# Two-layer hybrid trunk: groups 8 and 9 of the gated layers as a fifth pair of the seven-product form

**Trace summary.** The page is one execution under the profiler, slowest core; times in us unless marked ns, Lnnn a source line. Parts: engine busy times, 40 slices in busy tenths (PEclk is TensorE's granted clock), DMA queues, the critical chain, the costliest instruction groups (busy, mean ns, idle before and its releaser), DMA issues.

```text
span 2029.0 us, 25118 instructions
## 1 busy us (share of the span) xinstructions
PE 1986.2 (98%) x10329; PEld 1691.4 (83%) x10329; DVE 1082.9 (53%) x1495; ACT 630.3 (31%) x782; POOL 901.0 (44%) x598
## 2 busy tenths in 40 slices
PE   8999999999999999999999999999999999999997
PEld 7888888988878888888988888898988988888886
DVE  2556572554255566573555656363544663477545
ACT  3333332343332333322333332232222223233320
POOL 4554364622214535464455546443433344454533
PEclk9999999999999999999999999999999999999999
DMA  6232323321104231322423132231221104323221
GB/s 230 90 112 89 105 84 104 103 69 42 63 22 145 83 104 63 125 96 91 146 82 105 63 125 92 95 119 48 69 78 63 47 24 138 125 84 109 92 90 42
DMA packets 135138, 185.46 MB, mean 91 GB/s; under 512 B 3168, under 2 KB 119024, under 8 KB 135024
## 3 DMA queue, kind: packets, MB, share of 16 engines
q1 hardware_dynamic: 134864, 183.59, 27.2%
q10 hardware_dynamic: 160, 0.26, 0.1%
HBM read 181.48 MB, written 2.10 MB: 90 GB/s over the span
## 4 chain that ended last, share of the span: by engine, by line
PE 92%; DVE 4%; POOL 3%; ACT 1%; issue 0%; DMA 0%; SPq 0%; DVEq 0%; ACTq 0%
PE psum L1373 28%; PE psum L1374 28%; PE psum L1375 27%; PE psum L1633 3%; POOL w_lo L663 2%; PE psum L1578 2%; PE psum L1609 1%; PE psum L1394 1%; PE psum L1593 1%; DVE x L1047 0%; ACT w_hi L725 0%; DVE x L1207 0%; PE psum L1661 0%; PE psum L1671 0%; DMA raw<-in_ffn_w 0%
## 5 line engine op out<-in xcount | busy, mean ns | idle before, releaser
L663 POOL TENSOR_TENSOR w_lo<-raw,w_hi 128x512 fp32r<-128x512 f32 x524 | 846.2, 1648 | 964.0 <-ACT w_hi L725 939.5
L1373 PE MATMUL psum<-xt_hi,w_hi 128*128 128x512 f32 (+1 forms) x1824 | 679.4, 372 | 11.9 <-DVE xt_lo L946 7.5
L1374 PE MATMUL psum<-xt_lo,w_hi 128*128 128x512 f32 (+1 forms) x1824 | 674.3, 370 | 0.0
L1375 PE MATMUL psum<-xt_hi,w_lo 128*128 128x512 f32 (+1 forms) x1824 | 674.0, 369 | 0.0
L1373 PEld LDWEIGHTS psum<-xt_hi,w_hi 128*128 128x128 f32 x1824 | 347.2, 190 | 76.4 <-issue 11.2
L1375 PEld LDWEIGHTS psum<-xt_hi,w_lo 128*128 128x128 f32 x1824 | 347.0, 190 | 57.5
L1374 PEld LDWEIGHTS psum<-xt_lo,w_hi 128*128 128x128 f32 x1824 | 347.3, 190 | 55.7
L725 ACT ACTIVATE w_hi<-raw 128x2048 fp32r<-128x2048 f32 x133 | 253.6, 1910 | 308.5 <-PE psum L1375 307.8
L1007 DVE SCALAR_TENSOR_TENSOR x<-psum,x 128x512 f32<-128x512 f32 x224 | 145.4, 683 | 129.4 <-PE psum L1375 125.6
L739 ACT ACTIVATE gate<-psum 128x512 f32<-128x512 f32 x88 | 52.5, 598 | 309.8 <-PE psum L1375 309.8
L1047 DVE SCALAR_TENSOR_TENSOR x<-psum,x 128x512 f32<-128x512 f32 x128 | 86.2, 687 | 111.3 <-PE psum L1375 111.0
(11 more groups left out here) (151 smaller groups left out, 2252.3 us busy)
## 6 DMA issues: line engine op xcount, KB each, us to landing
raw<-in_ffn_w SPq DMA_DIRECT2D x116, 1024.0 KB, 5.4
raw_odd<-in_ffn_w SPq DMA_DIRECT2D x16, 1024.0 KB, 5.1
raw<-in_hgrn_w_in SPq DMA_DIRECT2D x16, 1024.0 KB, 5.4
raw<-in_attn_w_in SPq DMA_DIRECT2D x9, 1024.0 KB, 5.4
raw<-in_attn_w_out SPq DMA_DIRECT2D x4, 1024.0 KB, 5.0
raw<-in_hgrn_w_out SPq DMA_DIRECT2D x4, 1024.0 KB, 4.8
lng<-in_ln_g SPq DMA_DIRECT2D x6, 512.0 KB, 4.2
lnb<-in_ln_b SPq DMA_DIRECT2D x6, 512.0 KB, 5.3
```

The lines of the kernel that those rows point to most:

```text
L663: op = pool.tensor_tensor(w_lo[:, slot_of[s], cols], raw[:, slot_of[s], cols], w_hi[:, slot_of[s], cols].bitcast(F32), ALU.subtract)
L1373: pe.matmul(out_, w[0], xs[0], start=first, stop=False)
L1374: pe.matmul(out_, w[0], xs[1], start=False, stop=False)
L1375: return pe.matmul(out_, w[1], xs[0], start=False, stop=last)
```

**Timings so far.**

| what | value |
|---|---|
| median of three runs | 2031.14 us (2031.06 to 2031.51) |
| the profiled execution | 2030.7 us, span 2029.0 us |
| granted TensorE clock | 0.994 of full speed |
| PE busy | 1986.2 us, 98% of the span, 10329 matmuls and turns |
| DVE / POOL / ACT busy | 1082.9 / 901.0 / 630.3 us |
| chain that ended last | PE 92%, DVE 4%, POOL 3%, ACT 1% |

**Reference program.**

```python
def swiglu(x, w1, w3, w2):
    return (jax.nn.silu(x @ w1) * (x @ w3)) @ w2

for l in range(2):                    # D_MODEL 1024, D_FF 2816
    h = swiglu(x, ffn_w1[l, 0], ffn_w3[l, 0], ffn_w2[l, 0])
    x = layer_norm(DEEPNORM_ALPHA * x + 0.5 * h, ln_g[l, 0], ln_b[l, 0])
    h = hybrid_attention(x, ...) if l % 2 == 0 else hgrn2(x, ...)
    x = layer_norm(DEEPNORM_ALPHA * x + h, ln_g[l, 1], ln_b[l, 1])
    h = swiglu(x, ffn_w1[l, 1], ffn_w3[l, 1], ffn_w2[l, 1])
    x = layer_norm(DEEPNORM_ALPHA * x + 0.5 * h, ln_g[l, 2], ln_b[l, 2])
```

**Modification.** Groups 8 and 9 become pair 4 (NP from 4 to 5). Its products run in another order, P1, P6, P5, P7, P4, P2, P3; P1 and P6 go from PSUM to the kept tiles by ScalarE and are combined into x a second time, P5 and P7 are added by VectorE, and P4, P2 and P3 stay in PSUM, where the downs of group 10 for the same pieces accumulate onto them. Tiles end in the order 2, 3, 0, 1, and the next phase begins with the half that ends first. B21 and B22 of the last pair are split into the places of S1, S2, S3 and A22. In pair 0, ScalarE takes the slab s0+5 (w3 of group 2) ahead of A12, S1 and B11. The old `down`, `last_downs`, `hid_high` and `hid_low` go. The core of the diff:

```diff
-NP = 4
-UPS = 2 * NG - 1
-FFN_RING = UPS + 4
+NP = 5
+UPS = 2 * NG
+FFN_RING = UPS + 1
+LAST_PRODUCTS = ["P1", "P6", "P5", "P7", "P4", "P2", "P3"]
+LAST_FFN_BANKS = [bank[i] for i in (2, 0, 3, 1, 4, 6, 5, 7)]
...
 # ScalarE
+            def keep_last(f, name, b0, kept, weight):
+                act.wait_ge(kept_combined, 2 * N_COMBINED * f + N_COMBINED)
+                for t in range(2):
+                    act.wait_ge(product_done, product_count(f, NP - 1, name, t))
+                    act.activation(kept[:, t, :], bank[b0 + t][:], ACT.Copy, scale=weight / ALPHA).then_inc(last_kept, 1)
...
-                    for p in range(NP):
+                    for p in range(NP - 1):
+                        if p == 0:
+                            high(s0 + 4 * p + 5)
                         left_high(fi, p, "A12")
                         left_high(fi, p, "S1")
                         right_high(n, fi, p, "B11")
-                        high(s0 + 4 * p + 5)
+                        if p:
+                            high(s0 + 4 * p + 5)
...
+                    left_high(fi, p, "A12")
+                    left_high(fi, p, "S1")
+                    right_high(n, fi, p, "B11")
+                    left_high(fi, p, "S2")
+                    right_high(n, fi, p, "T2")
+                    high(s0 + UPS - 1)
+                    for name in ("S3", "S4", "A22"):
+                        left_high(fi, p, name)
+                    gates(G0 + NG - 1)
+                    keep_last(fi, "P1", 4, kept1, weight)
+                    right_high(n, fi, p, "T1")
+                    keep_last(fi, "P6", 6, kept6, weight)
+                    right_high(n, fi, p, "T3")
                     high(s0 + UPS)
...
+                    right_high(n, fi, p, "T4")
                     if n < last_phase:
                         high(s0 + FFN_RING)
+                    right_high(n, fi, p, "B21")
+                    right_high(n, fi, p, "B22")
+                    if n < last_phase:
                         high(s0 + FFN_RING + 1)
...
 # VectorE
-                    hiddens(G0 + NG - 2)
-                    add_product(fi, NP - 1, "P4", 4, [(1, 0)], weight)
-                    for k in range(8):
-                        add_piece(K0, k, weight, bank[4:8])
-                    hid_low(hid_odd, H0 + 1)
+                    hiddens(G0 + 2 * p + 1)
+                    for name in ("S1", "S3", "S2"):
+                        left_sum(fi, p, name)
+                    left_low(fi, p, "A12")
+                    left_sum(fi, p, "S4")
+                    add_product(fi, p - 1, "P4", 4, [(1, 0)], weight)
+                    for name in ("T3", "T1", "T2"):
+                        if name == "T2":
+                            right_low(n, fi, p, "B11")
+                        right_sum(n, fi, p, name)
+                    left_low(fi, p, "S1")
+                    left_low(fi, p, "S2")
+                    right_low(n, fi, p, "T2")
+                    for name in ("S3", "S4", "A22"):
+                        left_low(fi, p, name)
+                    right_low(n, fi, p, "T1")
+                    right_low(n, fi, p, "T3")
+                    right_sum(n, fi, p, "T4")
+                    combine_kept(fi, last_kept, 4 * fi + 4)
                     hiddens(G0 + NG - 1)
...
+                    right_low(n, fi, p, "T4")
+                    add_product(fi, p, "P5", 4, [(0, 1), (1, 1)], weight)
+                    right_low(n, fi, p, "B21")
+                    add_product(fi, p, "P7", 6, [(1, 0), (1, 1)], weight)
+                    right_low(n, fi, p, "B22")
+                    last_down_and_norm(n, K0, weight)
...
 # TensorE
-                    up(s0 + UPS - 1, G, up1_done, gate_done, 0)
-                    pe.wait_ge(product_added, N_ADDED * NP * (fi + 1))
-                    down(s0 + UPS, K0, H0)
-                    up(s0 + UPS + 1, G, up3_done, hid_done, 2)
-                    last_downs(n, s0 + UPS + 2, K0 + 1, H0 + 2)
+                    up(s - 2, G, up1_done, gate_done, 0)
+                    product(n, fi, p, "P1", 4, added(p - 1, "P4"))
+                    product(n, fi, p, "P6", 6, added(p - 1, "P3"))
+                    up(s - 1, G, up3_done, hid_done, 2)
+                    product(n, fi, p, "P5", 4, (last_kept, 4 * fi + 1, 4 * fi + 2))
+                    product(n, fi, p, "P7", 6, (last_kept, 4 * fi + 3, 4 * fi + 4))
+                    product(n, fi, p, "P4", 2, (hid_done, 2 * G + 1, 2 * G + 2), last=False)
+                    pe.wait_ge(gate_done, 2 * G + 2)
+                    for i in range(2):
+                        last_down(s, H0, i, 0, False)
+                        last_down(s, H0, i, 1, True)
+                    product(n, fi, p, "P2", 4, added(p, "P5", 2), last=False)
+                    product(n, fi, p, "P3", 6, added(p, "P7", 2), last=False)
+                    for i in (2, 3):
+                        if n < last_phase:
+                            turn(n + 1, i - 2)
+                        last_down(s, H0, i, 0, False)
+                        last_down(s, H0, i, 1, False)
```

More of the change, by code:

```diff
@@ L72 @@
 RIGHT_HALF = {RIGHT[name]: i % 2 for i, name in enumerate(PRODUCTS)}
-LEFT_SLOT = {name: i for i, name in enumerate(["A11", "A12", "S1", "S2", "S3", "S4", "A22"])}
+LAST_RIGHT_HALF = {RIGHT[name]: i % 2 for i, name in enumerate(LAST_PRODUCTS)}
+LEFT_SLOT = {name: i for i, name in enumerate(["A11", "A12", "S1", "S2", "S3", "A22", "S4"])}
 LEFT_SUMS = ["S1", "S3", "S2", "S4"]
@@ L77 @@
 RIGHT_ORDER = ["B21", "B11", "T2", "T1", "T3", "B22", "T4"]
+LAST_RIGHT_ORDER = ["B11", "T2", "T1", "T3", "T4", "B21", "B22"]
 ADDED = {"P1": 0, "P2": 2, "P6": 4, "P5": 6, "P7": 10, "P3": 14, "P4": 16}
-N_ADDED = 18
+LAST_ADDED = {"P5": 0, "P7": 4}
+N_PAIR_ADDED, N_ADDED = 18, 18 * (NP - 1) + 8
+N_COMBINED = 10
 def layout(phases):
@@ L212, in build_trunk @@
             for i in range(FFN_RING):
-                slot_of[s0 + i] = free[i] if i < RING else free[1 - i % 2] if i < UPS else free[(i + 1 - UPS) % RING - 2]
+                slot_of[s0 + i] = free[i] if i < RING else free[1 - i % 2]
+            free = [free[0], free[2], free[1]]
         else:
@@ L306, in build_trunk, with last_h @@
         sig_pos, sig_neg = gate, hid
-        def last_h(part, j):
-            return part[:, 2 * j:2 * j + 2, T // 2:T]
+        def last_h(part, j, first=False):
+            return part[:, 2 * j:2 * j + 2, 0:T // 2] if first else part[:, 2 * j:2 * j + 2, T // 2:T]
         neg_max = sb("neg_max", [P, 3, 4])
@@ L446, in build_trunk @@
                 last_raw[slot] = lo_ready, s + 1
[L447 to L451, removed]
+                if name is None and i < UPS:
+                    last_w[slot] = (up3_done if i % 2 else up1_done, 2 * (NG * f + i // 2) + 2)
+                elif name is None or name[0] == "down":
                     downs += 1
-                elif name is None or name[0] == "down":
-                    last_w[slot] = y_done, 8 * (downs + 1)
-                    downs += name is not None
+                    last_w[slot] = y_done, 8 * downs
                 else:
@@ L473, in left_source, with right_parts, right_source @@
                     "S3": hid[:, :, second], "S4": hid_odd[:, :, first]}[name]
-        def right_parts(n, name):
-            cols = slice(RIGHT_HALF[name] * SLAB // 2, (RIGHT_HALF[name] + 1) * SLAB // 2)
+        def right_parts(n, p, name):
+            if p == NP - 1 and name in ("B21", "B22"):
+                k = 2 * (name == "B22")
+                return [part[:, k:k + 2].rearrange("p k j t -> p (k j t)").rearrange("p (c n) -> p c n", c=2)
+                        for part in (a_hi, a_lo)]
+            half = (RIGHT_HALF if p < NP - 1 else LAST_RIGHT_HALF)[name]
+            cols = slice(half * SLAB // 2, (half + 1) * SLAB // 2)
             return [part[:, spare_slot[n], cols].rearrange("p (c n) -> p c n", c=2) for part in (w_hi, w_lo)]
-        def right_source(n, name):
-            if name in ("T1", "T3"):
-                return right_sums[:, name == "T1"].rearrange("p (c n) -> p c n", c=2)
+        def right_source(n, p, name):
+            if name in ("T1", "T3") or (name == "T4" and p == NP - 1):
+                return right_sums[:, name != "T3"].rearrange("p (c n) -> p c n", c=2)
             slab, half = {"B11": (0, 0), "B12": (0, 1), "B21": (1, 0), "B22": (1, 1), "T2": (0, 0), "T4": (1, 0)}[name]
@@ L488, in right_free @@
         def right_free(f, p, name):
-            at = PRODUCTS.index(RIGHT_USER[name])
+            order = PRODUCTS if p < NP - 1 else LAST_PRODUCTS
+            at = order.index(RIGHT_USER[name])
+            if p == NP - 1 and at >= 5:
+                return product_done, product_count(f, p, ("P7", "P4")[at - 5])
             if at >= 2:
-                return product_done, product_count(f, p, PRODUCTS[at - 2])
+                return product_done, product_count(f, p, order[at - 2])
             if p:
@@ L497, in build_trunk, with tiles_after, turn_bank @@
```

(139 more changed lines are left out.)

108 lines of the change are left out of this document (45 added, 63 removed).

**Effect.** New time over old: 1.0034, so close to no change.

The changed kernel takes 2038.49 us (median of 11 runs, 2033.94 to 2039.04) against 2031.06 us before (11 runs): ratio 1.0034, 95% interval 1.0025 to 1.0043. It is slower by 0.34%, some 7 us, where 2021.5 us had been forecast. The profiled execution took 2038.49 us with a span of 2036.7 us. Eight of the eleven runs took 2037.6 to 2039.0 us at a mean granted clock of 0.989 to 0.991, three took 2033.9 to 2034.8 us at 0.992 to 0.993; these three, too, are slower than the kernel before.

The account below looks back on a forecast made before the run. TensorE was taken to bound the gated layers; some 17.5 us removed, less some 2 us a layer (8 us in all) given back through VectorE's added work, gave a forecast of 2021.5 us, within 2015 to 2027.5.

Parts of the forecast that it names:

- 12 matmuls per layer go, 11 us in all: Gated layers: the fifth pair needs 84 matmuls instead of 96, saving 2.75 us a layer, 11 us in four.
- rounding the second up slab of pair 0 earlier gives 4.2 us: Pair 0 of each gated layer: earlier rounding removes TensorE's wait for the low half, 4.2 us in four places.
- a wait of 2.6 us for VectorE's sums: Ahead of the last downs, put in the gated layers: the wait has no counterpart after the change, saving 2.6 us.
- The three savings of the forecast: Gated layers: 11 us of matmuls, 4.2 us of low-half waits, 2.6 us of waits for sums; together some 17.5 us.
- VectorE finishes the combining near 341 us: End of a gated layer: VectorE ends the second combining as the last up ends, T4 nearly on time, 0 to 1 us lost.
- The strongest way to the other side: Layer ends: VectorE's low halves take twice as long beside GpSimd, last products wait, 5 us or more per layer lost; 2037 us.
- the first tile's turn waits about 1.4 us in each layer: End of a gated layer: VectorE is free for the first tile's norm about 1.4 us after its downs; the turn waits about as long.

**Why the prediction was wrong.**

The forecast was 2021.5 us and faster; the change made the kernel slower, by 0.34%.

**The main cause.** In the last pair VectorE has become the engine that sets the end of a gated layer. From 311 to 371 us it was busy 27.5 us before and 56.9 us after. Ten additions of a second combining stand in its queue ahead of the hidden values of group 10, and they take 10.7 us: the four that run while GpSimd makes the low half of the last down slab take 1.7 us each, the six behind them 0.6. ScalarE rounds T4 behind those hidden values, so T4's low half comes at 349.5 us; the product P4 waits 2.7 us for it, and the granted clock falls to its lower level (0.57 on the mean from 350 to 354 us), which costs 1.7 us more. With what the turns wait, each of the first three layers loses about 5.7 us and the fourth 4.4 us, against 2.75 us of matmuls saved. With the ten additions left out the kernel took 2027.25 us against 2029.81 for the kernel before; with all ten kept and GpSimd's work beside them cut to a quarter it took 2026.76 us; in both, P4 does not wait.

**That 12 matmuls per layer go, 11 us in all: right, and hidden.** 48 fewer ran. With the second combining left out and the sums of P5 and P7 cut to 32 columns the kernel took 2020.29 us against 2030.87 for the kernel before.

**That rounding the second up slab of pair 0 earlier gives 4.2 us: right.** Alone, in the kernel before, it took 2025.67 us against 2029.81, and the wait is gone from the trace.

**That a wait of 2.6 us for VectorE's sums goes with the old downs: wrong.** It was read from a list for the whole span by a shared line, and put down to the gated layers; all three waits stand in the second mixer and are unchanged. Their times in the trace of the kernel before would have shown it. (The three savings of the forecast also add up to 17.8 us, not the 17.5 it gives.)

**That VectorE finishes the combining near 341 us, so that P4 loses 0 to 1 us: the step that failed.** It finished at 344.8 us, and P4 waited 2.7 us. The queue was priced at 1.2 us for a half slab (1024 columns) and 0.65 us for a piece (512 columns or an addition), with nothing beside it. At these prices its 13 pieces, 8 half slabs and ten additions, counted from 311.2 us, end at 335.8 us; what fills the time to 341 the forecast does not say. Measured, four low halves ahead of the additions took some 4 us longer beside GpSimd, and the ten additions took 1.07 us each on average, up to 1.78, because GpSimd works beside them; with GpSimd's work cut to a quarter, 0.74. An operand that comes 0 to 1 us late by such a count is on an edge: VectorE had no gap from 331.9 to 346.1 us to absorb the 4 us. The Trainium skill, "SBUF — State Buffer", section "Who interferes with whom", says that a VectorE instruction with two SBUF inputs contends with a GpSimd instruction that reads SBUF, and that one with at most one SBUF input, outside the modes that use two ports, does not. The trace agrees: additions from SBUF slowed to up to 1.78 us, while sums with one input from PSUM kept to 0.62 us apiece at 349.4 to 351.8 us, with GpSimd running from 350.1.

**The strongest way to the other side, low halves at twice their time beside GpSimd with 5 us or more lost per layer and 2037 us, came near in the number and half in the mechanism.** All that is slower had been given a chance of 0.06. Low halves beside GpSimd did run at about twice their time or more (1.78 us instead of 0.69, 2.22 instead of 1.22; some 4 us in all), and the additions, which this way did not name, lost about as much again (10.7 us instead of 6.5). But of the last products P4 alone waited, and it did not wait where only the additions were relieved.

**What a wait costs was taken as its own length.** Ahead of P4 the fall of the clock added more than half of it again (1.68 us on 2.73).

**That the first tile's turn waits about 1.4 us in each layer: near in the number, by luck.** TensorE lost 0.55 us at the first turn and 0.77 us at the second, 1.3 us together, and in three layers, since the fourth has no turn behind it. The first wait was that short because P4's wait had already made TensorE late: with P4 freed it grew to 2.0 us, and with the additions put behind T4 it grew to 3.5 us, a 5.6 us wait ahead of P2 was added, and the kernel took 2064.66 us. Moving the additions did not help, since VectorE's work did not fit behind T4 either.

What stays open: 1.4 us of the 7.7 us between the two profiled spans came from the first 20 us, where the clock rose 3 us later in the profile after (matmuls of 256 columns start 0.21 us apart until 19.2 us instead of 16.0). The other runs' profiles scatter between 16.9 and 17.7, so it was taken as chance; it was not tried. No run kept all of the change's work and put GpSimd's slab at another time, or rounded T4 ahead of group 10's hidden values, so whether the fifth pair can be made to pay is not shown. Nor did a run relieve the low halves ahead of the additions.

**What to carry to other kernels.**

A form with fewer matmuls moves work to the engines that make its sums, and at the end of a stage, where no more matmuls stand between the products to cover them, it has to fit there: add up the helper engine's queue from the last input to the first thing that leaves, and price each instruction with what runs beside it, not with its mean over the span. A count that puts an operand within 1 us of its time, as here, should be taken as late. And a wait in a list for the whole span is located before it is credited to a change.

**What the runs showed of the hardware.**

- The same addition of two SBUF tiles of 128x512 took 0.68 us at best and 1.79 us at worst, by what GpSimd did; GpSimd's four pieces took 6.4 to 6.8 us beside such instructions and 5.0 us at 315.9 us in the kernel before. A step of the second tile's norm, of two SBUF inputs too, took 2.3 us instead of 1.3 at the first layer's end of the changed kernel, where GpSimd had begun the next phase's slab at 364.5 us; in the kernel before GpSimd began it at 365.1 us, behind the norm.
- Waits of nearly the same length had different effects on TensorE's clock: 2.0 us ahead of a turn was followed by slow matmuls in the run without the second combining (0.43 us apart from 364 us), and in the first layer of the run with a quarter of GpSimd's low half it was not (granted clock 1.00 from 357 to 370 us, 0.87 at the same place of the second layer). Waits of 1.05 us (for the low half, in the kernel before) left it at full. The 2.6 us wait behind the turn at the start of the third phase was followed by half rate in both kernels (before: granted clock 0.65 from 619 to 623 us), so the price of such a wait could have been read from the profile before.
